# Channel projections of two groups in one matmul over three places, sum of squares in halves, and the root by exp and ln

**Profile.** How to read it: one execution, slowest core, us unless ns; L and a number is a source line. 1 busy time by engine, 2 the same in 40 slices (tenths; PEclk the granted TensorE clock), 3 DMA queues, 4 the chain that set the end, 5 groups by cost and what they waited for, 6 DMA issues and landing times. The chain is left out here.

```text
span 905.6 us, 15086 instructions; the slowest of 8 cores (897.0 to 905.6 us)
## 1 busy us (share of the span) xinstructions
PE 853.2 (94%) x6318; PEld 784.8 (87%) x6318; DVE 541.9 (60%) x748; ACT 362.0 (40%) x530; POOL 55.6 (6%) x91
## 2 busy tenths in 40 slices
PE   4888999999999999999999799999996999989798
PEld 3888999999999999999999689898884777767586
DVE  3657755685558655875573452573333987978642
ACT  4533333343334234324431441422233575576530
POOL 1200000000000000000000000200000311000000
PEclk9999999999999999999999899999996999989899
DMA  7431254233523343234336431537745932320242
GB/s 200 130 117 71 73 161 132 87 94 117 175 79 97 114 140 119 93 113 141 101 120 173 105 99 48 158 124 208 231 152 128 244 99 67 72 82 2 52 181 93
DMA packets 68685, 108.53 MB, mean 120 GB/s; under 512 B 10309, under 2 KB 50250, under 8 KB 66698
## 3 DMA queue, kind: packets, MB, share of 16 engines
q1 hardware_dynamic: 68618, 107.57, 39.8%
HBM read 71.57 MB, written 32.57 MB: 115 GB/s over the span
## 5 line engine op out<-in xcount | busy, mean ns | idle before, releaser
L440 PE MATMUL a_chan_ps<-a_h_hi,a_wc_hi 128*128 128x256 f32 x640 | 187.2, 292 | 4.2 <-DVE a_h_lo L175 4.2
L441 PE MATMUL a_chan_ps<-a_h_lo,a_wc_hi 128*128 128x256 f32 x640 | 182.8, 286 | 0.0
L442 PE MATMUL a_chan_ps<-a_h_hi,a_wc_lo 128*128 128x256 f32 x640 | 182.8, 286 | 0.0
L454 PE MATMUL a_tok_ps<-a_wt_hi,a_h_hi 128*128 128x264 f32 (+1 forms) x512 | 158.8, 310 | 3.3 <-ACT a_tok L409 1.6
L456 PE MATMUL a_tok_ps<-a_wt_hi,a_h_lo 128*128 128x264 f32 (+1 forms) x512 | 158.2, 309 | 0.0
L455 PE MATMUL a_tok_ps<-a_wt_lo,a_h_hi 128*128 128x264 f32 (+1 forms) x512 | 158.1, 309 | 0.0
L440 PEld LDWEIGHTS a_chan_ps<-a_h_hi,a_wc_hi 128*128 128x128 f32 x640 | 124.4, 194 | 5.4 <-issue 4.9
L441 PEld LDWEIGHTS a_chan_ps<-a_h_lo,a_wc_hi 128*128 128x128 f32 x640 | 124.6, 195 | 0.4
L442 PEld LDWEIGHTS a_chan_ps<-a_h_hi,a_wc_lo 128*128 128x128 f32 x640 | 124.5, 195 | 0.0
L454 PEld LDWEIGHTS a_tok_ps<-a_wt_hi,a_h_hi 128*128 128x128 f32 x512 | 96.3, 188 | 4.1 <-ACT a_tok L409 1.8
L455 PEld LDWEIGHTS a_tok_ps<-a_wt_lo,a_h_hi 128*128 128x128 f32 x512 | 96.4, 188 | 0.0
(11 more groups left out here) (246 smaller groups left out, 1395.6 us busy)
## 6 DMA issues: line engine op xcount, KB each, us to landing
a_xt<-in_x_view SPq DMA_DIRECT2D x15, 1024.0 KB, 5.2
b_w_raw<-in_w_own SPq DMA_DIRECT2D x17, 512.0 KB, 6.5
i_keys<-ks SPq DMA_DIRECT2D x32, 256.0 KB, 5.3
tok<-a_tok SPq DMA_DIRECT2D x16, 388.0 KB, 4.4
km<-a_km_tok SPq DMA_DIRECT2D x16, 384.0 KB, 4.7
b_v<-tok SPq DMA_DIRECT2D x7, 776.0 KB, 9.3
b_km<-km SPq DMA_DIRECT2D x7, 768.0 KB, 7.1
ks<-a_ks_hi SPq DMA_DIRECT2D x16, 256.0 KB, 2.2
```

Of the source, the lines that this page charges most:

```text
L440: nc.tensor.matmul(out, wc_hi[:, i, k, :], hi[:, k, :], start=(k == 0), stop=False)
L441: nc.tensor.matmul(out, wc_hi[:, i, k, :], lo[:, k, :], start=False, stop=False)
L442: mm = nc.tensor.matmul(out, wc_lo[:, i, k, :], hi[:, k, :], start=False, stop=(k == KC - 1))
L454: nc.tensor.matmul(out, hi[:, k, t], wt_hi[half][:, k, :], start=(k == 0), stop=False)
```

**Old kernel.**

| what | us |
|---|---|
| three timed runs | 907.16, 976.63, 1004.82 |
| the profiled execution, its own time | 907.41 |
| its span on the slowest core (core 6) | 905.6 |
| spans of the 8 cores | 897.0 to 905.6 |
| TensorE busy (PE) | 853.2 (94%) |
| VectorE busy (DVE) | 541.9 (60%) |
| ScalarE busy (ACT) | 362.0 (40%) |
| GpSimd busy (POOL) | 55.6 (6%) |

**Task.**

```python
def _rmsnorm(x, g):
    xf = x.astype(jnp.float32)
    y = xf * lax.rsqrt(jnp.mean(xf * xf, axis=-1, keepdims=True) + EPS)
    return (y * g.astype(jnp.float32)).astype(x.dtype)
...
h = _rmsnorm(x, norm_g)
proj = h @ w_in
(qa, ka, va, za, qm, km, vm, im, fm, om, zm, qs, ks, vs, zs) = jnp.split(proj, idx, axis=-1)
...
qk_m = jax.nn.silu(_causal_dwconv(jnp.concatenate([qm, km], axis=-1), conv_w, conv_b))
```

**Patch.** Groups 0 to 3 are still taken one at a time. Groups 4 to 15 are taken in pairs: each channel block is one accumulation of 24 matmuls over 512 columns, which are two of three places of `h_hi` and `h_lo`; the token matmuls follow for the first and then for the second group. The three places share one tensor each, and the first two raw weight buffers lie where place 0 is. The squares lie in the space that `qk` uses later. The normalisation runs up to two groups ahead, by a table for groups 1 to 3 and by the order in `pair` later. The sum of squares over the 8 chunks is three additions of halves, of 1024, 512 and 256 elements per partition, in place of one reduction. The square root and VectorE's reciprocal become Ln and then Exp with scale -0.5, both on ScalarE. The order of the DMA issues follows the new order. The functions named `single` and `pair` below appear once for each engine.

```diff
     def reduce(self, dve, g):
         dve.wait_ge(self.squared, g)
-        if g > 1:
-            dve.wait_ge(self.totalled, g)
-        self.nc.vector.tensor_reduce(self.col_sum[:], self.squares[:].rearrange("p k t -> p t k"), AX.X, ALU.add).then_inc(self.summed, 1)
+        dve.wait_ge(self.scaled, g * KC)
+        for step, half in enumerate((KC // 2, KC // 4)):
+            self.nc.vector.tensor_tensor(self.squares[:, 0:half, :], self.squares[:, 0:half, :], self.squares[:, half:2 * half, :], ALU.add).then_inc(self.halved, 1)
+            dve.wait_ge(self.halved, 2 * (g - 1) + step + 1)
+        self.nc.vector.tensor_tensor(self.inv[:], self.squares[:, 0, :], self.squares[:, 1, :], ALU.add).then_inc(self.summed, 1)
     def total(self, pe, g):
         pe.wait_ge(self.summed, g)
         pe.wait_ge(self.rooted, g)
-        self.nc.tensor.matmul(self.total_ps[:], self.ones[:], self.col_sum[:], start=True, stop=True).then_inc(self.totalled, 1)
+        self.nc.tensor.matmul(self.total_ps[:], self.ones[:], self.inv[:], start=True, stop=True).then_inc(self.totalled, 1)
     def root(self, act, g):
+        if g:
+            act.preload_act_table_set("natural_log_exp_and_others")
         act.wait_ge(self.totalled, g + 1)
-        if g:
-            act.wait_ge(self.inverted, g)
-        self.nc.scalar.activation(self.root_[:], self.total_ps[:], ACT.Sqrt, scale=1.0 / D_MODEL, bias=self.eps[:]).then_inc(self.rooted, 1)
-    def invert(self, dve, g):
-        dve.wait_ge(self.rooted, g + 1)
-        if g:
-            dve.wait_ge(self.scaled, g * KC)
-        self.nc.vector.reciprocal(self.inv[:], self.root_[:]).then_inc(self.inverted, 1)
-        dve.wait_ge(self.inverted, g + 1)
+        self.nc.scalar.activation(self.inv[:], self.total_ps[:], ACT.Ln, scale=1.0 / D_MODEL, bias=self.eps[:]).then_inc(self.logged, 1)
+        act.wait_ge(self.logged, g + 1)
+        self.nc.scalar.activation(self.inv[:], self.inv[:], ACT.Exp, scale=-0.5).then_inc(self.rooted, 1)
...
+    SLOTS = 3
+    SINGLES = 4
+    phases = [(g,) for g in range(SINGLES)] + [(g, g + 1) for g in range(SINGLES, GROUPS, 2)]
+    phase_of = {g: n for n, groups in enumerate(phases) for g in groups}
+    LAST = len(phases) - 1
+    def slot(g):
+        return (g + 1) % SLOTS
+    def unit(g, i):
+        return phase_of[g] * CHAN_BLOCKS + i
+    def kept_through(g, i, blocks):
+        n = phase_of[g]
+        return sum(len(phases[p]) for p in range(n)) * blocks + i * len(phases[n]) + phases[n].index(g) + 1
+    def moving(h, groups, k):
+        slots = sorted(slot(g) for g in groups)
+        if len(slots) == 1:
+            return h[:, slots[0], k, :]
+        return h[:, slots[0]:slots[1] + 1:slots[1] - slots[0], k, :]
+    def columns(g):
+        slots = sorted(slot(x) for x in phases[phase_of[g]])
+        at = slots.index(slot(g)) * GROUP
+        return slice(at, at + GROUP)
+    OPEN, KM, KS, TOK1, TOK3 = range(5)
+    SQUARE = {(1, OPEN): 2, (1, TOK1): 3, (2, KS): 4, (3, KM): 5}
+    TOTAL = {(1, KM): 2, (1, TOK3): 3, (2, TOK1): 4, (3, KS): 5}
+    ROOT = {(1, KM): 2, (1, TOK3): 3, (2, TOK1): 4, (3, KS): 5}
+    HIGH = {(1, KS): 2, (2, OPEN): 3, (2, TOK3): 4, (3, TOK1): 5}
+    REDUCE = {(1, OPEN): 2, (1, TOK3): 3, (2, KS): 4, (3, KM): 5}
+    SCALE = {(1, KM): 2, (2, OPEN): 3, (2, TOK3): 4, (3, KS): 5}
+    LOW = {(1, KS): 2, (2, OPEN): 3, (2, TOK3): 4, (3, TOK3): 5}
...
-        h_hi = [sb(f"h_hi{b}", [P, KC, GROUP], F32R) for b in range(2)]
-        h_lo = [sb(f"h_lo{b}", [P, KC, GROUP], F32R) for b in range(2)]
...
+        h_hi, h_lo = (sb(n, [P, SLOTS, KC, GROUP], F32R) for n in ("h_hi", "h_lo"))
...
+        def reuse(act, g):
+            if slot(g) == 0 and g < SLOTS:
+                act.wait_ge(w_ready, CHAN_BLOCKS + 2)
+                act.wait_ge(last_ready, 1)
+            if g >= SLOTS:
+                act.wait_ge(tok_done, (g - SLOTS + 1) * 2 * GTILES)
+        norm = Normaliser(nc, sb, ps, sem, [xt[:]], lambda g: h_hi[:, slot(g)], lambda g: h_lo[:, slot(g)], reuse,
+                          space[:, 0:KC * GROUP].rearrange("p (k t) -> p k t", k=KC))
...
+                for n, groups in enumerate(phases):
+                    first, last = groups[0], groups[-1]
+                    if n in (2, 3):
+                        next_x(n + 2)
+                    if len(groups) == 2 and n < LAST:
+                        next_x(last + 2)
+                    for g in groups:
+                        store_keys(g)
+                    if n in (0, 1):
+                        next_x(n + 2)
+                    if n == 3:
+                        next_x(6)
+                    if n == LAST - 1:
+                        sp.wait_ge(norm.summed, GROUPS - 1)
+                        sp.dma_start(space[:, 0:KC * P].rearrange("p (k c) -> p k c", c=P), A["w_own"][0]).then_inc(first_in, 16)
+                    if len(groups) == 2:
+                        store_tokens(first)
+                        store_km(first)
+                        if n < LAST:
+                            next_x(last + 3)
+                    if n == LAST:
                         for m, raw in enumerate(token_raw):
                             sp.dma_start(raw, A["w_own"][TOKEN_BLOCK + 1 + m]).then_inc(token_in, 16)
-                    sp.wait_ge(km_tok_kept, g + 1)
-                    sp.dma_start(A["km"][:, tiles, :], km_tok[:]).then_inc(km_out, 16)
+                    if last % 4 == 3:
+                        store_mk(last)
+                    store_tokens(last)
+                    store_km(last)
...
+                def pair(first, last, more):
+                    if more:
+                        norm.square(act, last + 1)
+                    for m in range(KM_BLOCKS):
+                        for g in (first, last):
+                            keep_km(g, m)
+                        if m == 1 and more:
+                            norm.root(act, last + 1)
+                    keep_halo(first)
+                    if more:
+                        norm.high(act, last + 1)
+                    for b in range(KS_BLOCKS):
+                        for g in (first, last):
+                            high_keys(g, b)
+                    if more:
+                        norm.square(act, last + 2)
+                    finish_conv(first)
+                    for v in range(2 * GTILES):
+                        keep_tokens(first, v)
+                        if v == 1 and more:
+                            norm.root(act, last + 2)
+                    if more:
+                        norm.high(act, last + 2)
+                    keep_halo(last)
+                    finish_conv(last)
+                    for v in range(2 * GTILES):
+                        keep_tokens(last, v)
...
+                def channels(groups, i):
+                    g = groups[0]
+                    u = unit(g, i)
+                    if g == 0:
+                        pe.wait_ge(w_ready, i + 1)
+                    wait_bank(u)
+                    out = chan_ps[:, u % 3, 0:len(groups) * GROUP]
+                    for k in range(KC):
+                        if u == 0:
+                            pe.wait_ge(norm.chunk_ready, k + 1)
+                        hi, lo = moving(h_hi, groups, k), moving(h_lo, groups, k)
+                        nc.tensor.matmul(out, wc_hi[:, i, k, :], hi, start=(k == 0), stop=False)
+                        nc.tensor.matmul(out, wc_hi[:, i, k, :], lo, start=False, stop=False)
+                        mm = nc.tensor.matmul(out, wc_lo[:, i, k, :], hi, start=False, stop=(k == KC - 1))
+                    mm.then_inc(chan_done, 1)
...
+                def single(g):
+                    if g:
+                        pe.wait_ge(norm.h_ready, g)
+                    for i in range(CHAN_BLOCKS):
+                        channels((g,), i)
+                        if i == KM_BLOCKS - 1:
+                            ahead(g, KM)
+                    ahead(g, KS)
+                    for v in range(2 * GTILES):
+                        tokens(g, v)
+                        if g == 0 and v == 0:
+                            norm.total(pe, 1)
+                        if v == 1:
+                            ahead(g, TOK1)
+                    ahead(g, TOK3)
+                    turn(g)
+                def pair(first, last, more):
+                    pe.wait_ge(norm.h_ready, last)
+                    for i in range(CHAN_BLOCKS):
+                        channels((first, last), i)
+                        if i == 0 and first > SINGLES:
+                            turn(first - 1)
+                        if i == 1 and more:
+                            norm.total(pe, last + 1)
+                    for v in range(2 * GTILES):
+                        tokens(first, v)
+                        if v == 1:
+                            if more:
+                                norm.total(pe, last + 2)
+                            turn(first)
```

(231 more changed lines are left out.)

138 lines of the change are left out of this document (21 added, 117 removed).

**Estimate beforehand.** The prediction took TensorE to bound the kernel where the change acts. Its terms summed as 907.4 - 10 - 2 + 3 + 2 = about 900 us; it predicted 899 us, range 892 to 907.

**Effect.** Change in run time: +1.2%.

The change made the kernel slower: the ratio to the kernel before is 1.0117, with a 95% interval of 1.0089 to 1.0145, which is about 10.6 us on 907. The undisturbed runs took 913.3, 917.1 and 917.7 us against 902.8 to 907.2 us before; the medians, 924.6 against 906.4 us, also hold disturbed runs, in which cores of one die show a lower granted clock, and which the ratio leaves out. The forecast was 899 us.

What follows compares the result with a forecast made beforehand.

Steps and rivals of the forecast that it cites:

- Silu behind the convolution and a table load: In each pair, the second group's Silu delays emptying its first token bank: perhaps 0.3 us a pair, 2 us lost.
- The gain of the wide matmul: Channel matmuls in pairs: one of 512 columns replaces two of 256, 0.014 us each, 720 times, 10 us gained.
- The start: Group 1's normalisation, which is waited for, gets shorter: perhaps 2 us gained.
- totals that come late: Groups 1 and 2: totals asked of TensorE before their x is loaded and squared, an estimated 3 us lost.
- The forecast's own way to the other side: In every pair TensorE waits 3 us for the normalised second group or a token bank, 5 more at start: about 918 us.

**Why the prediction was wrong.**

The forecast was 899 us, within 2% and a little faster, with a range of 892 to 907 us. Measured was a ratio of 1.0117, about 917 us. The terms of the sum give 900.4 us; the forecast stood 1 us lower without a term for it.

**The main cause.** The slowdown comes from one wait that was not seen. In a pair the tokens of the second group follow those of the first at once, and their tile buffer is free only after a chain that starts when the first group is done: issue the stores of its tokens, behind them load the shifted rows of the group before the pair, subtract on GpSimd. TensorE waited 1.25 to 3.3 us for it in nearly every pair, 6.2 to 12.1 us in all by core, and behind waits of 2.07, 3.11 and 2.98 us on the slowest core the granted clock fell to the lower level for some microseconds. With that load and subtraction moved to the start of the pair, and nothing else, the waits and the falls in the pairs were gone and the kernel took 901.3 us (ratio 0.9937), 16 us less.

**The step that failed.** The forecast did say that the second group's first token bank would be emptied late. But it put that down to Silu behind the convolution and a table load, and to 0.3 us a pair, 2 us in all. Silu was done some 1.6 us before the bank was wanted, so it cost nothing. The wait of ScalarE on `steps_made`, GpSimd's subtraction, stood in the code of both kernels and was left out of the sum: the 14 us of channel matmuls between two groups' tokens had hidden it, and the change took them away. The term measured 16 us in place of 2.

**Waits were priced as waits only.** On core 0, about 6 us of the loss were the lower clock behind the waits. With the channel matmuls over 256 columns and the chain as it was, the clock fell behind the waits all the same, so it is the waits and not the width. No term of the sum stood for the clock, though the clock of 1.00 in this stage had been read from a kernel in which TensorE never stopped there.

**The gain of the wide matmul was read rightly in its kind and somewhat high.** 10 us were forecast. With the chain out of the way, 512 against 256 columns measured 8.8 us in the stage and 7 us in the time.

**The start came close.** 2 us were forecast for the new normalisation; alone in the kernel before, it measured 2.9 us. 3 us were forecast against it for totals that come late; the order of the change measured 4 us.

**The parts.** Normalisation -2.9, order +4.1, wide matmuls -6.9, chain +16.3: +10.6 us, the measured 1.17% of 907. These are the steps from one kernel to the next, from the one before to the changed one, so their sum is no check of them. The forecast's own way to the other side, 3 us of waits a pair for the second group or a token bank and an end at 918 us, met the total and named the bank. But it lay outside the range of 892 to 907 us, it put the waits down to the three places for the normalised groups, and its terms, 18 us of waits, 5 us more at the start and 12 us gained, are not those measured: the total met is in part luck.

**What to carry to other kernels.**

When two units of work are moved next to each other, list every semaphore that the second one waits for, on every engine that serves it, and write beside each how long its chain is and what lay between the two before. A buffer that is freed through a load and a third engine is such a chain even where that engine is busy for 6% of the time. Then ask whether each link needs the one before it or only stands behind it in a queue: here the load could be issued a channel phase earlier, and the chain cost nothing. And in a stage where TensorE never stops, a new stop of some microseconds is to be priced with the slower matmuls behind it, on the worst of the cores.

**What the runs showed of the hardware.**

The chain's length differs from core to core through the load of the shifted rows: GpSimd waited 4.5 us for it in one pair of core 2 and 7.56 us in one pair of core 0. The subtraction itself is not constant either. It took 1.26 us on core 0, with VectorE idle, and 2.47 us on core 2, where it ran beside VectorE's subtraction of two operands in SBUF (timelines of VectorE and GpSimd, core 2):

```profile
316.96 2.29 DVE L185 TENSOR_TENSOR a_h_lo<-a_xt,a_h_hi 128x2048 fp32r<-128x2048 f32 x1
```

```profile
317.90 2.47 POOL L415 TENSOR_TENSOR a_shift<-a_shift,a_tok 128x512 f32<-128x512 f32 x1 [4.50 <-DMA a_shift<-vs]
```

GpSimd starts while VectorE's instruction runs until 319.25, and ends at 320.37, some 1.1 us after it: nearly its whole 1.26 us lie behind VectorE's end. The Trainium skill, "SBUF — State Buffer", section "Who interferes with whom", says that a VectorE instruction with two SBUF inputs contends with a GpSimd instruction that reads SBUF; the trace agrees. On the eight cores of the changed kernel 28 subtractions ran into VectorE's low part, and every one of them ended 1.13 to 1.15 us after it; those that met no VectorE instruction took 1.26 to 1.30 us, and those beside nothing but VectorE's copy of the transposes out of PSUM 1.27 to 1.30 us. So on the cores where the load landed early, the subtraction ran into VectorE's low part, and the wait of TensorE was 1.25 us all the same. In the last pair VectorE makes no low part, and there core 2 did not wait.

After waits of 1.25 us, in five pairs of core 2, the clock stayed at 1.00. After a wait of 2.07 us that ended at 205.1 us, on core 0, it fell, to 0.66 as a mean of 5 us (busy time by engine):

```profile
205.00:210.00 5.00, 4.94 (x19) 4.94 (x20) 0.00 (x0) 0.29 (x2) 0.00 (x0) 0.66 0.67 160
```

With the wait of 3.11 us it was 0.70 from 265 to 270 us and 0.62 from 270 to 275. On the other cores of this kernel it fell with waits of 2.39 us (core 1) to 3.29 us (core 5), and not with one of 2.22 us (core 6); at the start it fell with a wait of 1.79 us for a total (core 6, at 133 us). With the channel matmuls over 256 columns it fell with one of 2.08 us (core 0) and not with one of 2.48 us (core 1). So these runs show no sharp length of a wait from which it falls.
